# Seven row slots instead of four in a mixer that hosts expert look-ups, and more rows placed in its convolution and key stages

**Trace summary.** One profiled execution on the slowest core, in us unless ns is written; L12 is line 12 of the kernel. 1 busy time (PEld: TensorE's weight loads), 2 busy tenths in 40 slices (PEclk: granted clock), 3 DMA queues, 4 the chain that ended last, 5 costly groups with the idle time before them and its releaser, 6 DMA issues. The chain is left out here.

```text
span 5168.9 us, 86188 instructions
## 1 busy us (share of the span) xinstructions
PE 3600.1 (70%) x35186; PEld 2712.6 (52%) x35186; DVE 2543.8 (49%) x5984; ACT 1027.7 (20%) x2622; POOL 1720.8 (33%) x1745
## 2 busy tenths in 40 slices
PE   7989886986666886656625798888200355977798
PEld 6777674875444553554401487766200011766677
DVE  2746537667665273785640034653899200143310
ACT  1234311222222111332200123431000000112300
POOL 0000002335776354466777200000377775000000
PEclk9999987996888897777857899998655667988899
DMA  5422235877887687678999541003499998312242
GB/s 212 131 103 112 112 104 217 298 242 256 297 314 272 253 334 280 222 248 295 319 379 409 213 146 55 3 27 101 160 402 406 404 409 345 118 49 68 82 153 99
DMA packets 298902, 1117.59 MB, mean 216 GB/s; under 512 B 33680, under 2 KB 39072, under 8 KB 289952
## 3 DMA queue, kind: packets, MB, share of 16 engines
q0 software_dynamic: 221184, 805.40, 42.4%
q1 hardware_dynamic: 77344, 306.90, 17.1%
HBM read 1111.13 MB, written 1.05 MB: 215 GB/s over the span
## 5 line engine op out<-in xcount | busy, mean ns | idle before, releaser
L2086 POOL DMA_INDIRECT ring<-in_peer_u,expert_number x620 | 731.0, 1179 | 1735.0 <-DVE expert_number L2384 1198.5
L2044 DVE CUSTOM_DVE_ANT_0 ring<-ring,tok 128x1024 f32<-128x1024 f32 x620 | 749.5, 1223 | 226.7 <-DMA ring<-in_peer_u,expert_number 211.7
L2069 PE MATMUL psum<-spare,picked 128*32 128x512 f32 x1728 | 312.1, 856 | 405.1 <-DMA spare<-in_peer_v,expert_turned 394.9
L2100 POOL DMA_INDIRECT spare<-in_peer_v,expert_turned x432 | 409.8, 949 | 116.3 <-issue 109.9
L2069 PEld LDWEIGHTS psum<-spare,picked 128*32 128x32 f32 x1728 | 65.5, 132 | 648.1 <-issue 648.1
L176 PE MATMUL psum<-h,weight_ring 128*128 128x256 f32 x1728 | 383.6, 386 | 22.6 <-PEq L95 22.6
L176 PEld LDWEIGHTS psum<-h,weight_ring 128*128 128x128 f32 x1728 | 334.7, 194 | 70.9 <-issue 23.9
L1793 PE MATMUL psum<-h,weight_ring 128*128 128x256 f32 x1344 | 294.3, 380 | 3.4 <-PEq L95 3.4
L2235 DVE SCALAR_TENSOR_TENSOR x_tokens<-psum,gate,x_tokens 128x128 f32<-128x128 f32 x32 | 8.6, 343 | 566.2 <-PE psum L2224 566.2
L1793 PEld LDWEIGHTS psum<-h,weight_ring 128*128 128x128 f32 x1344 | 254.8, 190 | 41.6 <-issue 7.4
L1316 PE MATMUL psum<-h,weight_ring 128*128 128x256 f32 x1056 | 237.0, 386 | 8.7 <-PEq L95 8.7
(11 more groups left out here) (575 smaller groups left out, 7095.5 us busy)
## 6 DMA issues: line engine op xcount, KB each, us to landing
weight_ring<-in_w_in SPq DMA_DIRECT2D x226, 512.0 KB, 3.5
ring<-in_ada_w SPq DMA_DIRECT2D x24, 1024.0 KB, 12.0
weight_ring<-in_w_q SPq DMA_DIRECT2D x48, 512.0 KB, 3.4
weight_ring<-in_ada_w SPq DMA_DIRECT2D x16, 1024.0 KB, 6.7
weight_ring<-in_w_out SPq DMA_DIRECT2D x32, 512.0 KB, 3.5
gate_ring<-in_w_gate SPq DMA_DIRECT2D x32, 512.0 KB, 3.4
weight_ring<-in_w_mlp_in SPq DMA_DIRECT2D x32, 512.0 KB, 3.3
weight_ring<-in_w_mlp_out SPq DMA_DIRECT2D x8, 2048.0 KB, 7.7
```

Source lines behind the costliest of these rows:

```text
L2044: dve.tensor_tensor_reduce(place.rows, place.rows, b.tok[:, tile, :], 1.0, 0.0, ALU.mult, ALU.add, b.dots[:, tile, slot:slot + 1]).then_in ...
L2069: mm = pe.matmul(out, place.window.columns[:, strip, STRIP - 1 - c:2 * STRIP - 1 - c], part.rows[:, 512 * half:512 * half + 512], start=(c ...
L2086: pool.indirect_dma_start(place.rows, None, b.tables["u"], bass.IndirectOffsetOnAxis(ap=b.number[:, r:r + 1], axis=0)).then_inc(place.sem, 16)
L2100: pool.indirect_dma_start(part.rows, None, b.tables["v"], bass.IndirectOffsetOnAxis(ap=job.lists.turned[:, token:token + 1], axis=0)).then ...
```

**Old kernel.**

| what | value |
|---|---|
| median of 3 runs | 5158.03 us (5157.34 to 5189.77) |
| the profiled execution: its own time | 5170.97 us |
| the profiled execution: span | 5168.9 us |
| PE busy | 3600.1 us (70%) |
| DVE busy | 2543.8 us (49%) |
| POOL busy | 1720.8 us (33%) |
| row gathers, L2086 | 620 into the ring and 148 into spare slots |
| row products, L2044 | 749.5 us for 620, 1223 ns each |
| DMA | 1117.59 MB, mean 216 GB/s |
| hosting convolution stage | about 932 to 1063 us from the span's start |

**Task.**

```python
def peer(h, p):
    ...
    q = (hc @ p['w_q']).reshape(chunk, PEER_HEADS, 2, PEER_HALF)
    ...
    gw = jax.nn.softmax(best, axis=-1)
    u = jnp.take(p['peer_u'], eidx, axis=0)
    act = jax.nn.gelu(jnp.einsum('td,thkd->thk', hc, u).astype(jnp.float32), approximate=False) * gw
    v = jnp.take(p['peer_v'], eidx, axis=0)
    return jnp.einsum('thk,thkd->td', act.astype(hc.dtype), v)
...
yc, ctx_states = token_mixer(hc, p, None, (zero_state, zero_state), emit=not last)
y, _ = token_mixer(h, p, rows, ctx_states, emit=True)
x = x + gt1 * y
x = x + gt2 * peer(modulate(x, norm2_g[l], sh2, sc2), p)
```

**Patch.** The hosting mixer lends two halves of `x` and the vector `y` as three more row slots, now from the beginning up to the first RWKV unit, where the list is cut to the four of the ring. (In the mixer that gives outputs the same memory was lent before too, but only to value gathers in the units.) A row takes the free slot that was left longest ago, instead of the next in turn. Six places between the taps of the convolution use 5 rows each instead of 2; there are 3 more after the branch's last product and 5 instead of 4 behind them. With a job hosted, the first norm product stands behind weight block 18 instead of 15. The key stage uses two rows at every second block instead of every third, and 3 instead of 2 at its end.

```diff
@@ -1291,7 +1291,7 @@
                     marks["inverse"] = k.vec_step.count
                 if i == raised - 1:
                     first.sums(dve)
-                use_rows(k, dve, 1 + (i % 3 == 0))
+                use_rows(k, dve, 1 + (i % 2 == 0))
                 if i == spread + 1:
                     keys_normed(dve)
             if spread + 1 >= blocks:
@@ -1342,7 +1342,7 @@
 
                 dve.wait_ge(mu.sem, mu.at(blocks))
                 first.collect(dve)
-            use_rows(k, dve, 2)
+            use_rows(k, dve, 3)
 
         @block.gpsimd
         def _(pool):
@@ -1383,6 +1383,8 @@
                 more = buffers(k, inner, more=[4, 1024]).more
                 hosts = spare_rows(k, 8, *(more[:, j, :] for j in range(4)))
             project_keys(k, L, w, order, rhs, u, units[0], emit, None if emit else then, mod)
+            if k.job is not None:
+                k.job.shared.slots = k.job.shared.slots[0:4]
             enter_ring(k, hosts)
             for n, operands in enumerate(units):
                 rwkv_unit(k, u, operands, units[n + 1] if n + 1 < len(units) else None, mod, n)
@@ -1562,7 +1564,7 @@
     tables = [*(w[44 + n] for n in range(16)), *(w[n] for n in order[0:ahead]), *(w_oB.ap[n] for n in range(8)), *(w[n] for n in order[ahead:ahead + SLOTS_W])]
     hosting = k.job is not None
     long = len(taps) > 8
-    turn = min(blocks - 2, 31 if long else 15 if hosting else 9)
+    turn = min(blocks - 2, 31 if long else 18 if hosting else 9)
 
     def behind(n):
         return min(turn + n, blocks - 1)
@@ -1646,7 +1648,7 @@
                 if long and n >= 18:
                     shift_blocks(dve, n - 17)
                 if n + 1 < len(taps):
-                    use_rows(k, dve, 2)
+                    use_rows(k, dve, 5)
             marks["conv"] = vec.count
 
         @block.scalar
@@ -1731,8 +1733,9 @@
                 dve.wait_ge(k.act_step.sem, marks["closed", j])
                 dve.tensor_tensor(normed[:, j, :], normed[:, j, :], conv[:, j, :], ALU.mult).then_inc(vec.up(), 1)
                 marks["silu", j] = vec.count
+            use_rows(k, dve, 3)
             shift_blocks(dve, ahead - 2)
-            use_rows(k, dve, 4)
+            use_rows(k, dve, 5)
 
             dve.wait_ge(ev.sem, ev.at(16))
             for j in range(8):
@@ -1821,6 +1824,10 @@
         def rhs(t):
             return lambda j: t[:, j, :]
 
+        lent = x.rearrange("p j t -> p (j t)").rearrange("p (n c) -> p n c", n=2)
+        hosts = spare_rows(k, 8 if emit else 12, lent[:, 0], lent[:, 1], k.job.shared.y[:]) if k.job is not None else []
+        if k.job is not None:
+            k.job.shared.slots = [*k.job.shared.slots[0:4], *hosts]
         if not emit:
             with buffers_scope(k, z=[28, 256]) as s:
                 rwkv(k, L, s.z, states, False, dram.w_in[l], rhs(h), [*range(8, 16), 24, 25, *range(16, 24)], then=None if k.job is not None else then)
@@ -1840,8 +1847,6 @@
             with buffers_scope(k, zc=[16, 256], u=[8, 256 + 2 * reach]) as c:
                 gemm(k, weight(dram.w_in[l, 28:44], 8), rhs(h), c.zc[:], weight(dram.w_in[l, 44:52], 8))
                 conv_branch(k, L, dram.w_in[l], order, ahead, w_oB, rhs(h), ga, m, c.zc, c.u, s.z, reach, taps)
-            lent = x.rearrange("p j t -> p (j t)").rearrange("p (n c) -> p n c", n=2)
-            hosts = spare_rows(k, 8, lent[:, 0], lent[:, 1], k.job.shared.y[:]) if hosting else []
             host = None if ada is None else HostedModulation(k, ada, range(2, 10), after)
             rwkv(k, L, s.z, states, True, dram.w_in[l], rhs(h), order[ahead:], o[:], h[:], w_oA, hosts, [(x, dram.x)] if hosting else [], host)
         with buffers_scope(k, y=[8, 256], more=[4, 1024]) as s:
@@ -1974,7 +1979,7 @@
 
     def __init__(self, shared, lists, x, layer):
         self.shared, self.lists, self.x, self.layer = shared, lists, x, layer
-        self.row, self.fetched, self.places, self.turn, self.stage = 0, 0, {}, 0, 0
+        self.row, self.fetched, self.places, self.stage = 0, 0, {}, 0
         self.batch, self.batches_fetched, self.groups = 0, 0, {}
         self.weighed, self.finished, self.consumed, self.weights_kept = 0, 0, {}, {0: None, 1: None}
         self.banks = [6, 6]
@@ -2004,9 +2009,8 @@
 def place_row(job, r):
 
     if r not in job.places:
-        slots = job.shared.slots
-        job.places[r] = slots[job.turn % len(slots)].take()
-        job.turn += 1
+        free = [slot for slot in job.shared.slots if not slot.taken]
+        job.places[r] = min(free, key=lambda slot: slot.left).take()
     return job.places[r]
 
 
@@ -2043,7 +2047,7 @@
         dve.wait_ge(place.sem, place.landed)
         dve.tensor_tensor_reduce(place.rows, place.rows, b.tok[:, tile, :], 1.0, 0.0, ALU.mult, ALU.add, b.dots[:, tile, slot:slot + 1]
                                  ).then_inc(k.row_used.up(), 1)
-        place.slot.leave(k.row_used.sem, k.row_used.count, k.step)
+        place.slot.leave(k.row_used.sem, k.row_used.count, k.step, k.row_used.count)
         job.row, job.stage = r + 1, k.stages
 
 
@@ -2449,7 +2453,7 @@
         spare = buffers(k, inner, spare=[20, 1024], picked=[6, STRIPS, 2 * STRIP - 1])
         own, windows = b.slots, k.windows
         extra = spare_rows(k, 8, *(spare.spare[:, j, :] for j in range(20)))
-        b.slots, job.turn = [*own, *extra[0:4]], 4
+        b.slots = [*own, *extra[0:4]]
         k.spare_slots, k.own_slots, k.windows = extra[4:20], True, [Window(spare.picked[:, n]) for n in range(6)]
         with k.stage() as block:
 
```

**Effect.** Change in run time: +1.1%.

The changed kernel takes 5220.6 us (median of 7 runs, 5198.99 to 5230.83) against 5161.28 us of the kernel before (7 runs): a ratio of 1.0108, 95% interval 1.0087 to 1.0130. (The ratio is the record's; the two medians divided give 1.0115.) The forecast was 5146 us. The profiled execution took 5230.83 us with a span of 5228.7 us, beside 5170.97 and 5168.9 us of the one before. Places of the two traces can be compared to about 10 us only, since single executions differ by that much.

What follows compares the result with a forecast made beforehand. The prediction took TensorE to set the pace in the convolution and key stages and DMA to bound the finishing stage. Its terms, +5 +3 +10 -13 -14 -3 = -12 us, gave 5146 us, range 5124 to 5170 us.

Steps and rivals of the forecast that it cites:

- a unit with values takes 69 us, one without 59: First host's units: opening values at the second unit instead of the third makes one more unit cost 69 us, +10 us.
- Convolution and key stage: More rows there: +5 us for the convolution stage, rows ahead of the gating, and +3 us for three more in the key stage.
- The way to the slower side that the prediction named: Convolution stage: gathers saturate DMA, VectorE comes late, +20 instead of +5 us; last units give back only 5: 5169 us.
- Opening values at the second unit: First host's units: about 139 rows instead of 114 after the first unit, so values open one unit earlier, +10 us.
- The last two units: End of the first host's units: they lose some 17 rows and three batches, -13 us.
- The finish: Finishing stage, bound by DMA at 5 us a batch: it loses only two to four batches, -14 us.
- The second host: Second hosting mixer: it moves four rows and no unit border, about -3 us.

**Why the prediction was wrong.**

The prediction gave 5146 us and at most 5170, and a chance of 0.03 to a loss of over 1%; the change takes 5220.6 us against 5161.28, slower by 1.08% by the ratio on record (0.87 to 1.30%). The direction was wrong.

**The main cause was not in the sum.** The change lets a row write its running number into the field by which value batches sort the free slots. The three lent slots (x and y), once rows had used them, carry numbers over 100 where batches write at most 32, so the batches of the first hosting mixer's units never take them: 168 value gathers went to the four slots of the weight ring instead of 115, and none to the lent memory instead of 45. A batch then waits for gathers that could not be issued before the previous batch had ended. Shown twice on the chip: with a number of their own for the rows, and everything else of the change in place, the kernel is back at 1.0004 of the time before (0.9977 to 1.0031); with the lent slots taken from the values in the kernel before, and nothing else changed, it takes 1.0104 (1.0067 to 1.0141), as much as the change (1.0108). From the first unit to the eighth the changed kernel takes 523.8 us, with the rows' own number 471.9 and before the change 470.9: some 52 us are the fault's. The four units from the second with values on take 76.8 us each instead of 68.2, with DMA at 268 to 284 GB/s instead of 303 to 318, so it isn't bandwidth that is short.

The failed step is "a unit with values takes 69 us, one without 59", a price read before the change and carried over to units whose slots the change chooses in another way; in the changed kernel such a unit takes 76.8 us, and the sum had no term for it. The one line of the diff that adds an argument to the call of `leave` was read as belonging to rows alone. The 69 us were also read loosely: they are the width of a window, 1258 to 1327, that stops 14.6 us before its unit does. From start to start the first unit with values takes 78.1 us in the kernel before and the four behind it 66.7 to 70.2, so 69 is right for those alone.

The Trainium skill, "Trainium Kernel Development and Optimization", section Best Practices, advises double-buffering so that DMA overlaps with compute. The traces agree: with four slots for batches of four, TensorE stood idle 76.6 us before its batches in four units, with seven 42.3 us. Seven slots are less than two full sets and already took away nearly half of it.

**Convolution and key stage, forecast +8 us.** The first unit began 12.5 us late in the changed kernel, and 9.2 and 5.7 us late in the two other kernels with these same stages (rows with a number of their own, with values opened at the second unit and at the third). The mechanism was right: VectorE's wait for the norm product fell from 14.34 to 1.81 us, and TensorE waited 0.91 us for the convolution and 4.50 us for the gating; it was also busy 131.59 us instead of 128.28, at a granted clock of 0.98 instead of 1.00. The way to the slower side that the prediction named, gathers that saturate DMA here and cost 20 us, did not come about: the stage moved 347 GB/s and is 8 us longer.

**Opening values at the second unit, forecast +10 us.** They opened there: 139 rows were done by then instead of 114, as forecast. That unit took 85.7 us instead of 60.3, but the third, no longer the first with values, got shorter than its 78.1 us (67.5 with the sorting fault mended). The term is one more unit with values, and over the first three units it came to +6.4 us so mended (204.4 us against 198.0); with the fault these three took 223.5 us, +25.5.

**The last two units, forecast -13 us.** From the start of the seventh unit to the closing stage the changed kernel took 129.3 us against 140.8: -11.5. That this is so near to the forecast is luck, since the fault lengthens these units too: with the fault mended they took 122.3 us, -18.5, and with values in addition opened only at the third unit 106.3, -34.5.

**The finish, forecast -14 us for two to four batches.** The number of batches was right, but half of the account was missing. From the projection behind the closing stage to the second host it is 268.2 us against 286.7, -18.5; the closing stage itself took 70.5 us against 49.5. It has four batches instead of two, which share the four ring slots and cost 13 us each, where the finishing stage does one in 5. Two batches moved there are a loss. With the fault mended, opening the values at the second unit costs 0.59%: 1.0004 with it, and 0.9945 (0.9921 to 0.9968) with values opened at the third unit as before. The rows moved to the convolution and key stages, with the three slots lent to them, are thus a gain of 30 us by themselves, 5127.27 us against 5157.72, and the early opening takes it away.

**The second host, forecast -3 us.** From its first key product to its last batch 864.0 us against 871.6: -7.6, a difference that two executions can show without a cause.

**What the forecast had right behind the fault.** It gave 5146 us, 0.9977 of the 5158.03 us known then; with the fault mended the ratio is 1.0004, from 0.9977 to 1.0031, so the other terms together were off by some 14 us in the medians, which is not clear of the noise: the interval reaches down to the forecast. In the two traces the mended kernel is 9.2 us late at the first unit, 1.0 us slower from there to the eighth, 15.7 faster from the eighth to the closing stage, 20.9 slower in the closing stage, which had no term, and 15.0 faster from there to the second host's first unit: +0.4 us in all (2113.0 against 2112.6).

**What stays open.** Of the 59.8 us between the two spans, 12.3 arise behind the second job's last batch. From that batch to the third job's first one the kernel before took 1153.7 us and the changed kernel 1168.2. It doesn't go with the change: the kernel before with only its lent slots taken away took 1166.3, and the two with a number for rows alone, which have the same code there, took 1168.9 with values opened at the second unit and 1149.6 at the third. What makes this stretch come out long or short is open.

**What to carry to other kernels.**

When two kinds of work share a pool of buffers, a field that orders the free ones has to count the same thing for both: look for every reader of a field whose meaning a change alters. A number from a stage of the kernel before holds for the kernel after only if its buffers rotate as before; with as many buffers as one batch needs, the time of a batch is the whole round trip from freeing to landing, and extra work placed in such a stage costs that, not the transfer's share of bandwidth. Moving work to an earlier stage pays only where that stage has buffers to fetch ahead with.

**What the runs showed of the hardware that was not expected.**

A gather of 512 KB to the weight ring took 6.2 us from issue to landing (median, kernel before), and four in a row, issued 1.25 us apart on GpSimd, let the batch begin 10.75 us after the first issue in a unit of the changed kernel. In the closing stage of the run with a number for rows alone TensorE idled 9.9 to 10.9 us between batches for such a round, although DMA moved only 126 GB/s there (1681 to 1751 us). The Trainium skill, "DMA: Bandwidth & Descriptors", section Anatomy of one DMA (SWDGE, the path by GpSimd), gives about 2.0 us plus the bytes at 436 GB/s, an estimate of 3.2 us for this size; the 6.2 us measured in mixed traffic decide here.

The third job's stage moved 395 GB/s in the kernel before and 379 in the changed one, over 400 us in the same place. With one code there, two traces (a number for rows alone, values opened at the second and at the third unit) moved 377 and 396, and the stretch to the job's first batch differs by 19.3 us. A difference between two traces in that stage below this is no evidence.
